# A selection threshold by bisection: the odd block's midpoint is computed by VectorE instead of GpSimd

## The chip, the cores and the metric

The kernel runs one inference step on the 8 cores of one Trainium2 chip, as one launch. Each core takes one prompt sequence of 2048 tokens and 16 of the 128 sample sequences; the cores exchange nothing. The metric is the device time of the slowest core, in microseconds (us). Engines are named as the profile names them: PE is TensorE, DVE is VectorE, ACT is ScalarE, POOL is GpSimd, SP issues DMAs. The program is written by hand in order: each engine runs its own instructions in the order of the code, and engines meet only at semaphores.

## What is computed

Two layers, each a token mixer and an MLP. The change concerns the attention of layer 0 for the prompt group alone: for each query, an indexer scores all earlier keys, the 256 best are selected, and softmax attention runs over these.

```python
def dsa_select_attend(q, qi, wi, k, v, ki, q_pos, k_pos, topk, rel_bias):
    causal = k_pos[None, :] <= q_pos[:, None]
    idx = jnp.einsum('thd,sd->ths', qi.astype(F32), ki.astype(F32))
    score = jnp.einsum('th,ths->ts', wi.astype(F32), jax.nn.relu(idx))
    score = jnp.where(causal, score, -jnp.inf)
    _, sel = lax.top_k(score, topk)
    ...
    p = jax.nn.softmax(logits, axis=-1)
    o = jnp.einsum('tgrk,tkgd->tgrd', p, vs)
```

The kernel takes no sorted top-k. For each query (a partition) it looks for a threshold: 24 times it halves an interval, counting how many scores are at or above the midpoint. The mask from the last threshold is then added to the logits.

## The kernel before

The 2048 queries are 16 blocks of 128. Blocks go in pairs: pair p holds the even block 2p and the odd block 2p+1. Pair 0 needs no selection (256 keys at most). The attention runs in stages t = 1 to 8. In stage t three things are interleaved, in 29 shares (`NM`):

- index scores of pair t+1: PE multiplies (`index`, L667), ACT applies the relu (`relu`, L752), DVE sums the four heads into `acc` (`accumulate`, L819 and L822);
- attention of pair t-1: PE computes logits (L677, L679, L680), ACT the exponential (`exp`, L760), PE multiplies by the values and sums the denominators (L687, L688). Four times in a stage ACT inverts a denominator (L768, L770) and DVE scales an output (`output`, L866);
- the bisection of pair t, 24 steps (`NBIS`), one in each of shares 2 to 25.

A bisection step has a count and an update of the midpoint. The even block is counted by ACT (L775, the sign of score minus midpoint, summed over the row) and the odd block by DVE (L843, a comparison summed over the row). A count leaves a row sum in `cnt_e` or `cnt_o` by a short second instruction (READ_ACCUMULATOR). Both updates are made by POOL, in the fixed order even, odd, even, odd: `step_even` (L921 `gm_e`, then L924 `mid_e`) and `step_odd` (L937 `gm_o`, then L939 `mid_o`). Each works on 128 x 1 numbers. So POOL waits for ACT's count of step n, updates, waits for DVE's count of step n, updates, and only then looks at ACT's count of step n+1. Events (`c_e`, `c_o`: counted; `u_e`, `u_o`: updated) carry these waits.

DVE's program in a share is: the count (it waits for `u_o`), then an `output` where one is due, then the accumulates of the share (each waits for its relu). ACT's is: the count (it waits for `u_e`), the exponentials, then the relus. A relu waits until the accumulate two before it is done, since there are two buffers. The PE takes the index products of a share first, then logits and values.

After step 24 DVE writes both masks (`masks`, L854), the PE transposes them (L707), ACT and DVE copy them out (L782, L861), and stage t+1 begins. At its head DVE takes minimum and maximum of the scores (`bounds`, L835, L836) and POOL makes interval widths, the table `wh` of halved widths, and both first midpoints (`begin`, L909 to L915). After every second stage stands an output projection (L970).

The rows of a stage get longer from stage to stage: the odd block has 128 x (2t+2) scores, from 512 in stage 1 to 2048 in stage 7. Stage 8 has no bisection. The keys of index and attention differ too: the index of pair t+1 has 16, 16, 24, 24, 32, 32, 0 products in stages 1 to 7, the attention of pair t-1 has 6, 14, 22, 30, 38, 46, 54 units.

Later in the program the sample group runs a like bisection on DVE and ACT alone, with all midpoint updates on DVE (`select`, L1242 to L1253): a count, then four chained instructions on 64 x 1 numbers. It is not changed.

Of the kernel before, what the change touches and what calls it, by code (L numbers as in the profile page):

```python
# [9 lines left out]
ALU = mybir.AluOpType  # L10
# [13 lines left out]
NBIS = 24  # L24
# [612 lines left out]
def attend_next(u, n):  # L637
    keys = attend_keys(u[0] // 2)
    i = keys.index(u) + n
    return keys[i] if 0 <= i < len(keys) else None  # L640
# [13 lines left out]
def acc_of(k, b):  # L654
    return k.acc[b // 2 % 2][b % 2]
# [151 lines left out]


def attend_dve(k):
    v, E = k.nc.vector, k.E  # L810

    def accumulate(b, sc, h):
        acc, s0 = acc_of(k, b), sc * 512
# [14 lines left out]
    def bounds(p):  # L828
        for i in range(2):
            b = 2 * p + i  # L830
            acc = acc_of(k, b)
            v.wait_ge(*E.i_cau(b))
            if p >= 2:
                v.wait_ge(*E.u_o(p - 1, NBIS))
            v.tensor_reduce(out=k.lo[:, i:i + 1], in_=acc[:, 0:128 * b], axis=AX.X, op=ALU.min)  # L835
            v.tensor_reduce(out=k.mx[:, i:i + 1], in_=acc[:, 0:128 * (b + 1)], axis=AX.X, op=ALU.max).then_inc(*E.bnd.up(p, i))  # L836

    def count(p, it):
        b = 2 * p + 1
        v.wait_ge(*E.u_o(p, it))  # L840
        if it:
            v.wait_ge(*E.c_o(p, it - 1))
        v.tensor_scalar(out=k.maskb[1][:, 0:128 * (b + 1)], in0=acc_of(k, b)[:, 0:128 * (b + 1)], scalar1=k.mid_o[:, 0:1], scalar2=0.0,  # L843
                        op0=ALU.is_ge, op1=ALU.add, accum_out=k.cnt_o[:, 0:1]).then_inc(*E.c_o.up(p, it))

    def masks(p):
        for b in (2 * p, 2 * p + 1):
# [29 lines left out]
    for t in range(1, 9):  # L877
# [3 lines left out]
        for m in range(NM):  # L881
# [4 lines left out]
            for u in share(akeys, m):  # L886
                last = attend_next(u, -2)
# [13 lines left out]
def attend_pool(k):  # L901
    g, E, ch = k.nc.gpsimd, k.E, k.pool_chain

    def begin(p):
        g.wait_ge(*E.bnd(p, 1))
        if p >= 2:
            g.wait_ge(*E.m_b(2 * p - 1))
        for i in range(2):
            g.tensor_scalar(out=k.wid[:, i:i + 1], in0=k.mx[:, i:i + 1], scalar1=1.0, scalar2=k.lo[:, i:i + 1], op0=ALU.add, op1=ALU.subtract).then_inc(*ch.up())  # L909
        g.wait_ge(*ch.now())  # L910
        for i in range(2):
            g.tensor_scalar(out=k.wh[i][:], in0=k.C("pow2"), scalar1=k.wid[:, i:i + 1], scalar2=None, op0=ALU.mult).then_inc(*ch.up())
        g.wait_ge(*ch.now())
        g.tensor_scalar(out=k.mid_e[:], in0=k.wh[0][:, 0:1], scalar1=k.lo[:, 0:1], scalar2=-1.0, op0=ALU.add, op1=ALU.mult).then_inc(*E.u_e.up(p, 0))
        g.tensor_scalar(out=k.mid_o[:], in0=k.wh[1][:, 0:1], scalar1=k.lo[:, 1:2], scalar2=None, op0=ALU.add).then_inc(*E.u_o.up(p, 0))  # L915

    def step_even(p, it):
        n = 128 * (2 * p + 1)
        g.wait_ge(*E.c_e(p, it))
        last = it == NBIS - 1  # L920
        g.tensor_scalar(out=k.gm_e[:], in0=k.cnt_e[:], scalar1=511.0 - n, scalar2=0.0 if last else 0.5, op0=ALU.is_lt, op1=ALU.subtract).then_inc(*ch.up())  # L921
        g.wait_ge(*ch.now())
        if not last:
            g.tensor_scalar(out=k.mid_e[:], in0=k.gm_e[:], scalar1=k.wh[0][:, it:it + 1], scalar2=k.mid_e[:, 0:1],  # L924
                            op0=ALU.mult, op1=ALU.add).then_inc(*E.u_e.up(p, it + 1))
            g.wait_ge(*E.u_e(p, it + 1))
        else:
            g.tensor_scalar(out=k.mid_e[:], in0=k.gm_e[:], scalar1=k.wh[0][:, it:it + 1], scalar2=k.mid_e[:, 0:1],
                            op0=ALU.mult, op1=ALU.add).then_inc(*ch.up())
            g.wait_ge(*ch.now())  # L930
            g.tensor_scalar(out=k.tau_e[:], in0=k.mid_e[:], scalar1=-1.0, scalar2=None, op0=ALU.mult).then_inc(*E.u_e.up(p, NBIS))
            g.wait_ge(*E.u_e(p, NBIS))

    def step_odd(p, it):
        g.wait_ge(*E.c_o(p, it))
        last = it == NBIS - 1
        g.tensor_scalar(out=k.gm_o[:], in0=k.cnt_o[:], scalar1=255.5, scalar2=1.0 if last else 0.5, op0=ALU.is_ge, op1=ALU.subtract).then_inc(*ch.up())  # L937
        g.wait_ge(*ch.now())
        g.tensor_scalar(out=k.mid_o[:], in0=k.gm_o[:], scalar1=k.wh[1][:, it:it + 1], scalar2=k.mid_o[:, 0:1],  # L939
                        op0=ALU.mult, op1=ALU.add).then_inc(*E.u_o.up(p, it + 1))  # L940
        g.wait_ge(*E.u_o(p, it + 1))

    g.wait_ge(*E.cst_in(0))
    for p in range(1, 8):
        begin(p)
        for it in range(NBIS):
            step_even(p, it)
            step_odd(p, it)


def outproj_pe(k, ti):
# [1279 lines left out]
def attention_events(nc, E):  # L2231
# [4 lines left out]
    pu = [(p, it) for p in range(1, 8) for it in range(NBIS + 1)]  # L2236
# [4 lines left out]
    E.i_cau = Event(nc, "i_cau", range(16), after=E.kv_ko)  # L2241
    E.bnd = Event(nc, "bnd", [(p, i) for p in range(1, 8) for i in range(2)], after=E.kv_ws)
    E.u_e = Event(nc, "u_e", pu)
    E.u_o = Event(nc, "u_o", pu)
    E.c_e = Event(nc, "c_e", pi, after=E.kv_sd)
    E.c_o = Event(nc, "c_o", pi, after=E.kv_bf)
    E.m_b = Event(nc, "m_b", range(16), after=E.kv_w1)
# [213 lines left out]
def build_program():  # L2461
# [57 lines left out]
    k.ER = rms_events(nc)  # L2519
    projection_events(nc, k.E)  # L2520
    attention_events(nc, k.E)
    sample_events(nc, k.E)
    mlp_events(nc, k.E)
# [58 lines left out]
```

## Time and profile before

| | us |
|---|---|
| median of 3 runs | 3211.84 (3210.46 to 3212.94) |
| profiled execution, its own time | 3217.43 |
| span of its slowest core (core 1) | 3216.4 |
| spans of the 8 cores | 3192.4 to 3216.4 |
| busy: PE / DVE / ACT / POOL | 2539.4 / 1696.4 / 1241.7 / 522.8 |
| first to last bisection count of the prompt, DVE | 280.1 to 906.9 |

The profile is that of core 1. Its own time is 1.0 us above its span, and 5.6 us above the median of the unprofiled runs; differences are worked out inside the profiled execution and then taken off the median. Shares of the whole span say little here: the bisection stages take up only the stretch from 280 to 907 us, and before and after them other stages have other limits. In a timeline row the number in square brackets is the time that the engine sat idle before the instruction, and behind it stands the instruction that ended the wait.

### The profile page before, as it was taken

To read this page: it belongs to the slowest core of one execution; us is meant where nothing else is said; L and a number is where in the kernel's file an instruction comes from. 1 tells how busy PE (TensorE), PEld (TensorE's weight loads), DVE (VectorE), ACT (ScalarE), POOL (GpSimd) and SP (SyncE) were. 2 spreads that over 40 slices of the span, in tenths; PEclk is the share of its full clock that TensorE was granted. 3 is DMA by queue.
4 is the path that set the end of the run, shared out by engine and by line. 5 is a ranking of instruction groups with operands and counts; after the bars stand their busy time and mean duration, and the time that the engine had idled before them with its cause. 6 is when DMAs were issued, how large, how long until landed. Compare 5 with 4: busy or idle time off the path is not lost.

```text
span 3216.4 us, 48456 instructions; the slowest of 8 cores (3192.4 to 3216.4 us)
## 1 busy us (share of the span) xinstructions
PE 2539.4 (79%) x14326; PEld 1159.4 (36%) x14326; DVE 1696.4 (53%) x3135; ACT 1241.7 (39%) x2180; POOL 522.8 (16%) x1161
## 2 busy tenths in 40 slices
PE   5774567766687167599999869888798896999997
PEld 3331111212224055344444324343343342444444
DVE  3334667677623721345454656656466565446455
ACT  4654657688663322321112134244243343221111
POOL 0003434233212011100000012223122221000000
PEclk8985566788897566699999979899899997999999
DMA  6101000000003379813110233534435335121202
GB/s 128 63 30 29 1 1 1 1 1 1 1 1 56 56 128 171 128 34 50 30 28 13 42 81 114 138 105 125 105 118 139 98 113 98 21 46 27 40 1 108
DMA packets 111082, 198.64 MB, mean 62 GB/s; under 512 B 9488, under 2 KB 51152, under 8 KB 106704
## 3 DMA queue, kind: packets, MB, share of 16 engines
q0 software_dynamic: 57040, 94.15, 18.6%
q1 hardware_dynamic: 53792, 101.40, 9.7%
q8 instruction: 127, 2.08, 0.3%
q14 instruction: 123, 1.01, 0.1%
HBM read 240.50 MB, written 49.17 MB: 90 GB/s over the span
## 4 chain that ended last, share of the span: by engine, by line
PE 57%; DVE 14%; issue 10%; ACT 7%; DMA 7%; POOL 4%; DVEq 1%; ACTq 0%; POOLq 0%; SPq 0%
PE ps L1353 14%; PE ps L1368 14%; PE ps L1644 5%; DMA KB<-cache_k,IDX 4%; PE ps L1630 3%; PE ps L1736 3%; DVE maskb L843 3%; PE ps L970 2%; DVE QK L1887 1%; DVE t L1884 1%; PE ps L1311 1%; POOL mid_o L939 1%; PE ps L687 1%; PE ps L287 1%; DVE t L1885 1%
## 5 line engine op out<-in xcount | busy, mean ns | idle before, releaser
L1353 PE MATMUL ps<-hTm,W 128*128 128x512 bf16 (+1 forms) x2560 | 462.1, 343 | 0.0
L1368 PE MATMUL ps<-U,W 128*128 128x512 bf16 (+1 forms) x2560 | 459.3, 342 | 0.0
L1412 DVE TENSOR_TENSOR xT<-xT,ps 128x512 f32<-128x512 f32 (+1 forms) x640 | 368.3, 593 | 85.8 <-PE ps L1368 66.3
L1389 ACT ACTIVATE R<-ps 128x512 bf16<-128x512 f32 (+1 forms) x320 | 160.0, 521 | 634.2 <-PE ps L1353 631.7
L843 DVE TENSOR_SCALAR_CACHE_REDUCE maskb<-acc,mid_o 128x512 bf16<-128x512 f32 (+6 forms) x168 | 259.7, 1546 | 138.7 <-POOL mid_o L939 128.1
L1353 PEld LDWEIGHTS ps<-hTm,W 128*128 128x128 bf16 x2560 | 217.0, 98 | 243.8 <-issue 3.9
L1368 PEld LDWEIGHTS ps<-U,W 128*128 128x128 bf16 x2560 | 216.2, 98 | 241.7
L1402 DVE TENSOR_TENSOR U<-R 128x512 bf16<-128x512 bf16 (+1 forms) x320 | 115.3, 377 | 337.0 <-ACT R L1389 337.0
L687 PE MATMUL ps<-pT,Vall 128*128 128x512 bf16 x272 | 124.2, 457 | 202.7 <-ACT pT L760 194.0
L775 ACT ACTIVATE maskb<-acc,mid_e 128x384 bf16<-128x384 f32 (+6 forms) x168 | 210.6, 1254 | 96.3 <-POOL mid_e L924 68.6
L760 ACT ACTIVATE pT<-ps 128x512 bf16<-128x512 f32 x272 | 155.5, 587 | 93.2 <-PE ps L680 91.5
L1736 PE MATMUL ps<-OGT,Wor 128*128 128x512 bf16 x512 | 134.7, 412 | 23.9 <-DVE xT L1954 20.7
L1644 PE MATMUL ps<-Wv,hTr 128*128 128x512 bf16 (+1 forms) x544 | 137.2, 398 | 10.5 <-DVE QK L1887 5.8
L687 PEld LDWEIGHTS ps<-pT,Vall 128*128 128x128 bf16 x272 | 28.2, 104 | 322.7 <-issue 317.8
L1630 PE MATMUL ps<-hTr,Wqk 128*128 128x512 bf16 (+1 forms) x640 | 126.5, 356 | 14.3 <-DVE hTr L1319 6.8
L1644 PE MATMUL ps<-Wg,hTr 128*128 128x512 bf16 (+1 forms) x544 | 130.5, 383 | 0.0
L677 PE MATMUL ps<-qT,kT 128*128 128x512 bf16 x272 | 124.2, 457 | 5.2 <-ACT maskT L782 4.1
L688 PE MATMUL ps<-pT,onesb 128*128 128x512 bf16 x272 | 126.6, 466 | 0.0
L680 PE MATMUL ps<-maskT,identb 128*128 128x512 bf16 x272 | 124.2, 457 | 0.0
L1954 DVE TENSOR_TENSOR xT<-xT,ps 128x512 f32<-128x512 f32 (+1 forms) x160 | 93.7, 593 | 57.6 <-PE ps L1736 56.4
L1816 ACT CAST Sb<-Sf 128x1024 bf16<-128x1024 f32 x64 | 66.9, 1045 | 146.4 <-DVE Sf L1912 142.2
L752 ACT ACTIVATE rt<-ps,WIa 128x512 f32<-128x512 f32 (+3 forms) x160 | 97.8, 617 | 17.9 <-PE ps L667 15.5
(290 smaller groups left out, 3718.8 us busy)
## 6 DMA issues: line engine op xcount, KB each, us to landing
stb<-st_in SPq DMA_DIRECT2D x64, 512.0 KB, 4.5
r_s<-stb SPq DMA_DIRECT2D x64, 512.0 KB, 3.3
W<-w_mlp_in POOLq DMA_DIRECT2D x16, 1024.0 KB, 13.5
W<-w_mlp_out POOLq DMA_DIRECT2D x16, 1024.0 KB, 9.9
xs<-x_p SPq DMA_DIRECT2D x16, 512.0 KB, 7.6
RT<-rot SPq DMA_DIRECT2D x16, 512.0 KB, 5.5
y_p<-ys SPq DMA_DIRECT2D x16, 512.0 KB, 2.7
Wqk<-w_ret_in POOLq DMA_DIRECT2D x8, 512.0 KB, 13.4
```

The source lines that it names most:

```text
L687: pe.matmul(k.ps[4 + g][:], lhsT=k.Vall[:, j, g * 128:(g + 1) * 128], rhs=k.pT[i][:], start=(j == 0), stop=(j == b))
L688: pe.matmul(k.ps[6 + g][:], lhsT=k.onesb[:], rhs=k.pT[i][:], start=(j == 0), stop=(j == b)).then_inc(*E.pv.up(b, g, j))
L760: act.activation(out=k.pT[n % 2][:], in_=k.ps[2 + n % 2][:], func=AF.Exp).then_inc(*E.ex.up(b, g, j))
L775: act.activation(out=k.maskb[0][:, 0:128 * (b + 1)], in_=acc_of(k, b)[:, 0:128 * (b + 1)], func=AF.Sign, bias=k.mid_e[:, 0:1], accum_out=k ...
L843: v.tensor_scalar(out=k.maskb[1][:, 0:128 * (b + 1)], in0=acc_of(k, b)[:, 0:128 * (b + 1)], scalar1=k.mid_o[:, 0:1], scalar2=0.0, op0=ALU. ...
L1353: last = pe.matmul(k.ps[u % 4][:, 0:n], lhsT=k.W1[fg % 3][:, kc, ffc * 128:(ffc + 1) * 128], rhs=k.hTm[:, kc, t0:t0 + n], start=(kc == 0), ...
L1368: last = pe.matmul(k.ps[4 + u % 4][:, 0:n], lhsT=k.W2[fg % 3][:, c, oc * 128:(oc + 1) * 128], rhs=k.U[fg % 2][:, c, t0:t0 + n], start=(c = ...
L1389: act.activation(out=k.R[u % 2][:, 0:n], in_=k.ps[u % 4][:, 0:n], func=AF.Relu).then_inc(*E.u_r.up(l, fg, ffc, ti))
L1412: v.tensor_tensor(out=k.xT[:, oc, t0:t0 + n], in0=k.xT[:, oc, t0:t0 + n], in1=k.ps[4 + u % 4][:, 0:n], op=ALU.add).then_inc(*E.y_res.up(l, ...
L1630: last = pe.matmul(k.ps[bank + part][:, 0:n], lhsT=k.Wqk[:, kc, c0:c0 + 128], rhs=k.hTr[:, kc, t0:t0 + n], start=(kc == 0), stop=(kc == 7))
L1644: last = pe.matmul(k.ps[bank][0:rows, :], lhsT=k.hTr[:, kc, c0:c0 + rows], rhs=w[:, kc, :], start=(kc == 0), stop=(kc == 7))
L1736: last = pe.matmul(k.ps[bank + oc % 2][:, 0:n], lhsT=k.Wor[:, ec, oc * 128:(oc + 1) * 128], rhs=og[:, ec, 0:n], start=(ec == 0), stop=(ec ...
```

## The change

The two instructions of `step_odd` leave POOL and follow the count on DVE, each with a semaphore wait on the one before it. The first midpoint of the odd block still comes from POOL, and gets an event of its own, `b_o`. `bounds` waits for that event of the pair before, where it waited for the last `u_o`.

```diff
@@ attend_dve, bounds
             if p >= 2:
-                v.wait_ge(*E.u_o(p - 1, NBIS))
+                v.wait_ge(*E.b_o(p - 1))
@@ attend_dve, count
-        v.wait_ge(*E.u_o(p, it))
+        v.wait_ge(*(E.u_o(p, it) if it else E.b_o(p)))
         if it:
             v.wait_ge(*E.c_o(p, it - 1))
         v.tensor_scalar(out=k.maskb[1][:, 0:128 * (b + 1)], in0=acc_of(k, b)[:, 0:128 * (b + 1)], scalar1=k.mid_o[:, 0:1], scalar2=0.0,
                         op0=ALU.is_ge, op1=ALU.add, accum_out=k.cnt_o[:, 0:1]).then_inc(*E.c_o.up(p, it))
+        last = it == NBIS - 1
+        v.wait_ge(*E.c_o(p, it))
+        v.tensor_scalar(out=k.gm_o[:], in0=k.cnt_o[:], scalar1=255.5, scalar2=1.0 if last else 0.5, op0=ALU.is_ge, op1=ALU.subtract).then_inc(*ch.up())
+        v.wait_ge(*ch.now())
+        v.scalar_tensor_tensor(out=k.mid_o[:], in0=k.gm_o[:], scalar=k.wh[1][:, it:it + 1], in1=k.mid_o[:], op0=ALU.mult, op1=ALU.add).then_inc(*E.u_o.up(p, it + 1))
@@ attend_pool, begin
-        g.tensor_scalar(out=k.mid_o[:], in0=k.wh[1][:, 0:1], scalar1=k.lo[:, 1:2], scalar2=None, op0=ALU.add).then_inc(*E.u_o.up(p, 0))
+        g.tensor_scalar(out=k.mid_o[:], in0=k.wh[1][:, 0:1], scalar1=k.lo[:, 1:2], scalar2=None, op0=ALU.add).then_inc(*E.b_o.up(p))
@@ attend_pool
-    def step_odd(p, it):
-        g.wait_ge(*E.c_o(p, it))
-        last = it == NBIS - 1
-        g.tensor_scalar(out=k.gm_o[:], in0=k.cnt_o[:], scalar1=255.5, scalar2=1.0 if last else 0.5, op0=ALU.is_ge, op1=ALU.subtract).then_inc(*ch.up())
-        g.wait_ge(*ch.now())
-        g.tensor_scalar(out=k.mid_o[:], in0=k.gm_o[:], scalar1=k.wh[1][:, it:it + 1], scalar2=k.mid_o[:, 0:1],
-                        op0=ALU.mult, op1=ALU.add).then_inc(*E.u_o.up(p, it + 1))
-        g.wait_ge(*E.u_o(p, it + 1))
-
...
         for it in range(NBIS):
             step_even(p, it)
-            step_odd(p, it)
```

The first place is POOL at the head of a stage: the interval widths and tables, the first midpoints, and the first step. Before:

```order
L909 TENSOR_SCALAR wid<-mx,lo 128x1 x2
L912 TENSOR_SCALAR wh_111<-cst,wid 128x24
L912 TENSOR_SCALAR wh_112<-cst,wid 128x24
L914 TENSOR_SCALAR mid_e<-wh_111,lo 128x1
L915 TENSOR_SCALAR mid_o<-wh_112,lo 128x1
L921 TENSOR_SCALAR gm_e<-cnt_e 128x1
L924 TENSOR_SCALAR mid_e<-gm_e,wh_111,mid_e 128x1
L937 TENSOR_SCALAR gm_o<-cnt_o 128x1
L939 TENSOR_SCALAR mid_o<-gm_o,wh_112,mid_o 128x1
```

And now:

```order
L914 TENSOR_SCALAR wid<-mx,lo 128x1 x2
L917 TENSOR_SCALAR wh_111<-cst,wid 128x24
L917 TENSOR_SCALAR wh_112<-cst,wid 128x24
L919 TENSOR_SCALAR mid_e<-wh_111,lo 128x1
L920 TENSOR_SCALAR mid_o<-wh_112,lo 128x1
L926 TENSOR_SCALAR gm_e<-cnt_e 128x1
L929 TENSOR_SCALAR mid_e<-gm_e,wh_111,mid_e 128x1
```

The odd pair is gone from each of the 24 steps; the even pair of the next step stands right behind that of this one.

The second place is DVE in stage 6, where `acc_96` is the odd block that is being counted and `acc_97` the even block of the next pair, whose heads are summed from ACT's two buffers `rt`:

```order
 L843 TENSOR_SCALAR maskb_100,cnt_o<-acc_96,mid_o 128x1792
-L866 TENSOR_TENSOR qT<-ps,rden 128x4x128
+L847 TENSOR_SCALAR gm_o<-cnt_o 128x1
+L849 SCALAR_TENSOR_TENSOR mid_o<-gm_o,wh_112,mid_o 128x1
+L871 TENSOR_TENSOR qT<-ps,rden 128x4x128
 L819 TENSOR_SCALAR acc_97<-rt_103,WIs 128x512
```

Both update instructions stand between the count and whatever DVE did behind it: an output and an accumulate here.

The third place is the share before it on the same engine, where, as in most shares, only an accumulate follows the count:

```order
 L822 SCALAR_TENSOR_TENSOR acc_97<-rt_104,WIs,acc_97 128x512
 L843 TENSOR_SCALAR maskb_100,cnt_o<-acc_96,mid_o 128x1792
+L847 TENSOR_SCALAR gm_o<-cnt_o 128x1
+L849 SCALAR_TENSOR_TENSOR mid_o<-gm_o,wh_112,mid_o 128x1
 L822 SCALAR_TENSOR_TENSOR acc_97<-rt_103,WIs,acc_97 128x512
```

The accumulate stood directly behind the count and stands now behind the update.

## Rows read from the trace of the kernel before

**Rows 1.** Waits, 274 to 1010 us: engine line waited for, us, times, longest.

```profile
DVE maskb L843 <- POOL mid_o L939: 128.1, 155, 1.7
...
ACT maskb L775 <- POOL mid_e L924: 68.6, 98, 2.0
...
DVE acc L822 <- ACT rt L752: 17.6, 19, 2.0
```

**Rows 2.** Windows, first to last odd count (5 of 7): us, PE PEld DVE ACT POOL busy, PEclk, DMA, GB/s.

```profile
280.07:329.41 49.34, 14.79 (x36) 2.84 (x35) 24.55 (x62) 27.36 (x70) 28.16 (x92) 0.53 0.00 1
341.28:394.27 52.99, 31.81 (x67) 5.36 (x68) 32.46 (x62) 37.41 (x79) 28.88 (x92) 0.50 0.00 1
...
608.95:683.90 74.95, 51.20 (x152) 13.15 (x153) 58.00 (x76) 68.44 (x111) 32.70 (x92) 0.80 0.00 1
705.60:786.59 80.99, 52.97 (x176) 14.71 (x177) 65.10 (x75) 77.15 (x118) 33.58 (x92) 0.89 0.00 1
826.81:906.87 80.06, 51.36 (x178) 17.87 (x178) 55.95 (x49) 71.83 (x99) 25.93 (x92) 0.83 0.00 1
sum 466.26, PE 289.76 PEld 71.12 DVE 327.51 ACT 388.10 POOL 211.55; mean PE 41.39 PEld 10.16 DVE 46.79 ACT 55.44 POOL 30.22
```

**Rows 3.** Timeline, stage 7, one step: start us, us, engine line op.

```profile
835.13 0.19 ACT L775 ACTIVATION_READ_ACCUMULATOR maskb<-acc,mid_e 128x1 f32 x1
...
836.28 0.08 DVE L843 DVE_READ_ACCUMULATOR maskb<-acc,mid_o 128x1 f32 x1
836.31 1.90 ACT L775 ACTIVATE maskb<-acc,mid_e 128x1920 bf16<-128x1920 f32 x1
...
836.53 0.22 POOL L937 TENSOR_SCALAR gm_o<-cnt_o 128x1 f32<-128x1 f32 x1 [0.31 <-DVE maskb L843]
...
836.92 0.34 POOL L939 TENSOR_SCALAR mid_o<-gm_o,wh,mid_o 128x1 f32<-128x1 f32 x1 [0.17 <-POOL gm_o L937]
...
837.45 2.35 DVE L843 TENSOR_SCALAR_CACHE_REDUCE maskb<-acc,mid_o 128x2048 bf16<-128x2048 f32 x1 [1.08 <-POOL mid_o L939]
```

**Rows 4.** Timeline, stage 1, POOL goes from the even to the odd update.

```profile
289.39 0.61 ACT L775 ACTIVATE maskb<-acc,mid_e 128x384 bf16<-128x384 f32 x1 [1.41 <-POOL mid_e L924]
289.51 0.22 POOL L937 TENSOR_SCALAR gm_o<-cnt_o 128x1 f32<-128x1 f32 x1 [0.22 <-POOL mid_e L924]
...
290.44 0.75 DVE L843 TENSOR_SCALAR_CACHE_REDUCE maskb<-acc,mid_o 128x512 bf16<-128x512 f32 x1 [1.16 <-POOL mid_o L939]
```

**Rows 5.** Timeline, stage 6, an accumulate behind the count.

```profile
758.06 2.08 DVE L843 TENSOR_SCALAR_CACHE_REDUCE maskb<-acc,mid_o 128x1792 bf16<-128x1792 f32 x1 [0.78 <-POOL mid_o L939]
...
760.06 0.75 DVE L822 SCALAR_TENSOR_TENSOR acc<-rt,WIs,acc 128x512 f32<-128x512 f32 x1
760.30 0.58 POOL L937 TENSOR_SCALAR gm_o<-cnt_o 128x1 f32<-128x1 f32 x1 [1.48 <-DVE maskb L843]
...
761.59 2.08 DVE L843 TENSOR_SCALAR_CACHE_REDUCE maskb<-acc,mid_o 128x1792 bf16<-128x1792 f32 x1 [0.78 <-POOL mid_o L939]
```

**Rows 6.** Timeline, sample group, 1072.9 to 1073.9: the update on DVE.

```profile
1072.92 0.20 DVE L1246 TENSOR_SCALAR cG<-cG,cS 64x1 f32<-64x1 f32 x1 [0.18 <-DVE mrow L1242]
1073.23 0.15 DVE L1248 TENSOR_SCALAR cG<-cG 64x1 f32<-64x1 f32 x1
1073.49 0.21 DVE L1250 SCALAR_TENSOR_TENSOR smid<-cG,sWH,smid 64x1 f32<-64x1 f32 x1
1073.81 0.15 DVE L1253 TENSOR_SCALAR nmid<-smid 64x1 f32<-64x1 f32 x1
```

**Rows 7.** Timeline, stage 1: a DVE accumulate begins while POOL updates.

```profile
286.83 0.34 POOL L924 TENSOR_SCALAR mid_e<-gm_e,wh,mid_e 128x1 f32<-128x1 f32 x1 [0.25 <-POOL gm_e L921]
...
287.00 0.75 DVE L822 SCALAR_TENSOR_TENSOR acc<-rt,WIs,acc 128x512 f32<-128x512 f32 x1
```

**Rows 8.** Timeline, end of stage 7: the odd mask and its transposes.

```profile
911.07 1.28 DVE L854 TENSOR_SCALAR maskb<-acc,mid_o 128x2048 bf16<-128x2048 f32 x1 [0.71 <-POOL mid_o L939]
...
914.39 1.00 PE L707 MATMUL ps<-identb,maskb 128*128 128x128 bf16 x15
```

More of the change, by code:

```diff
@@ L809, in attend_dve @@
 def attend_dve(k):
-    v, E = k.nc.vector, k.E
+    v, E, ch = k.nc.vector, k.E, k.dve_chain
     def accumulate(b, sc, h):
@@ L2243, in attention_events @@
     E.u_e = Event(nc, "u_e", pu)
-    E.u_o = Event(nc, "u_o", pu)
+    E.u_o = Event(nc, "u_o", [(p, it) for p in range(1, 8) for it in range(1, NBIS + 1)])
+    E.b_o = Event(nc, "b_o", range(1, 8), after=E.kv_vo)
     E.c_e = Event(nc, "c_e", pi, after=E.kv_sd)
```

## The prediction

> **What bounds the kernel now.** The change touches only the stretch from 280 to 907 us, so I read that first, in the table of waits. Its largest entry on the engines around the bisection is DVE waiting for POOL's odd midpoint: 128.1 us in 155 waits; ACT waits 68.6 us for the even one [rows 1]. A wait costs something only if the waiting engine sets the stage's pace, so I looked next at busy time in the seven stretches from the first to the last odd count [rows 2]. They last 466.3 us together. DVE is busy 327.5 of them, ACT 388.1, PE 289.8, POOL 211.6: no engine is full, and DMA is at 0.00. What bounds these stages is a loop of latencies: count, update, count. From stage 1 to stage 7 the picture shifts. In stage 1 everybody is half idle. In stage 6 ACT is busy 77.15 of 80.99 us, nearly full.
>
> Then the timeline, for the loop itself. In a step of stage 7 the odd count takes 2.35 us and its row sum is out at 836.36, POOL's `gm_o` starts at 836.53, `mid_o` at 836.92, and the next count at 837.45 [rows 3]. The round trip is 1.09 us, the step 2.35 + 1.09 = 3.44 us. The even loop has one too: ACT's row sum is out at 835.32 and its next count starts at 836.31, 0.99 us later [rows 3], time that ACT fills with exponentials. In stage 1 the two loops collide on POOL: `gm_o` sits 0.22 us behind `mid_e`, and the count starts only 1.16 us after DVE went idle [rows 4]. A POOL cycle of two updates is about 2 x (0.22 + 0.17 + 0.34 + 0.22) = 1.90 us, and the steps of stage 1 cannot be shorter. In stage 6 an accumulate (0.75 us) fills most of the round trip, DVE idles 0.78 us by its row, and `gm_o` takes 0.58 us beside it instead of 0.22 [rows 3, 5].
>
> **The price of the new update.** No row of the prompt's bisection shows it, but the sample group's does the same thing on DVE, with 64 partitions instead of 128 [rows 6]. Behind the row sum DVE idles 0.18 us; the instruction of `gm_o`'s form (L1248, constants only) starts 0.26 us before that of `mid_o`'s form (L1250); the next dependent instruction starts 0.32 us after it. So the gap between two odd counts becomes 0.18 + 0.26 + 0.32 = 0.76 us, against 1.09 us at best today. With independent work behind the update, that work starts when the 0.21 us instruction is nearly out; rows in a chain overlap by 0.08 us, so the cost ahead of it is 0.18 + 0.26 + 0.13 (0.21 - 0.08) = 0.57 us. Here is the catch: today an accumulate is done inside the round trip and costs little; then it stands behind 0.57 us in which DVE does nothing else. In stage 6 a step with one accumulate is 761.59 - 758.06 = 3.53 us today [rows 5] and becomes 2.08 + 0.57 + 0.67 = 3.32 us. With two accumulates' worth of work behind the count a step is at least 2.08 + 2 x 0.67 = 3.42 us today and becomes 3.99: those steps lose.
>
> Bounds for the unknown price: not below the two small instructions back to back, 0.15 + 0.21 = 0.36 us; not above POOL's round trip of 1.09, of which 0.90 would then stand ahead of other work. I take 0.76 and 0.57, since the form and the engine are the same and an instruction on 128 x 1 reads as few columns as one on 64 x 1.
>
> **The sum on DVE.** A stretch consists of DVE's busy time in it and of its idle time. The busy time stays (the two small instructions are priced inside the gap); the idle time becomes 0.57 us for each of the 23 intervals, plus 0.19 (0.76 - 0.57) where nothing else stands in the share: 11, 10, 3, 3, 0, 0 and 20 intervals in stages 1 to 7, by the program. For stage 1 that is 24.55 + 23 x 0.57 + 11 x 0.19 = 39.8 us. All seven are 39.8, 47.5, 55.8, 63.0, 71.1, 78.2 and 72.9 us, against 49.3, 53.0, 61.1, 66.9, 75.0, 81.0 and 80.1 (five of the seven stand in rows 2). The sum is 428.2 against 466.3: idle time on DVE falls from 466.3 - 327.5 = 138.8 us to 161 x 0.57 + 47 x 0.19 = 100.7 us, 38 us less. All stages gain, stage 6 least (2.8 us), stage 1 most (9.5 us). At the upper bound of the price the idle time would be 161 x 0.90 + 47 x 0.19 = 153.8 us, 15 us more than today; at the lower one DVE would gain over 80 us, and ACT's 388 us of busy time and its waits would set the stages instead.
>
> **What of it reaches the end.** Three deductions. First, DVE also waits for ACT's relus, 17.6 us in all [rows 1]; I estimate half within the stretches, 9 us, and leave these waits as they are. Second, stage 1: the even loop is not shortened on POOL. Its step is ACT's count of 0.61 us [rows 4], about 0.1 for the row sum and 0.99, together 1.70 us or 39 us in 23 steps, and shares with an inverted denominator (two more ACT instructions) go beyond it. I take 1.6 us off there, an estimate. Third, stage 7: ACT is busy 71.83 of 80.06 us [rows 2], and some exponentials wait for PE; DVE's 7.2 us cannot all come through, and I take 2.7 off, an estimate between 0 and 7.2. What ends a stage is then as before: the last exponentials, values and transposes. The odd mask is not what the transposes wait for at the end of stage 7; it is ready at 912.35, they start at 914.39 [rows 8]. So 38 - 9 - 1.6 - 2.7 = 24.7 us. The span of this profile becomes 3192, and off the median of 3211.8 that is **3187 us**.
>
> Costed at nothing: the changed wait in `bounds` (the first midpoint is 24 steps old), and POOL's freed time, which nothing else uses. No DMA stands on POOL between the stages, so none moves.
>
> **A rule to weigh.** POOL's `gm_o` takes 0.22 us beside a DVE count and 0.58 beside an accumulate, which it waits out [rows 3, 5]. Today the even update mostly runs under DVE's count and is spared; once the odd update no longer spaces it, it drifts and can meet accumulates, 0.36 us each time; the 1.6 us taken off stage 1 have room for four such meetings, and from stage 3 on the even loop has that much to spare. The other way round, an accumulate that began 0.17 us into a POOL update still took 0.75 us [rows 7], so DVE seems not to pay. The Trainium skill, SBUF — State Buffer, section "Who interferes with whom", says that a DVE instruction with two SBUF inputs contends with a GpSimd instruction that reads SBUF, and that the one which starts first makes the other wait. By that rule the new `mid_o` update, with two SBUF inputs, would also wait behind POOL's even update; the trace agrees for POOL waiting on DVE and not, in rows 7, for DVE waiting on POOL.
>
> **Rivals.** (1) More comes through: ACT, no longer held by POOL's order, runs ahead, relus are ready earlier and the 9 us shrink. Then the gain is 32 to 40 us, 3172 to 3180. For it: ACT idles 68.6 us on the even midpoint, mostly because POOL sat waiting for the odd count. Against: DVE's own sum allows no more than 38. (2) Less comes through: ACT sets the late stages. It is busy 68.44 of 74.95 and 77.15 of 80.99 us in stages 5 and 6 [rows 2], and a relu is held until DVE's accumulate two before it, which now comes 0.57 us later. If only stages 1 to 3 and half of stage 7 give, it is 5 + 3 + 2 + 2, less a few us lost in shares with two pieces of work: 8 to 12 us, 3200 to 3204. (3) Nothing: the even loop, through ACT, PE and the relus, is the real loop and the odd one was only slightly behind it. For it: in stage 6 ACT idles 3.8 us against DVE's 15.9 [rows 2]. Against: ACT waits for the even midpoint in all stages [rows 1], and POOL's fixed order is what holds it there. Then 3206 to 3214. (4) Slower: POOL's even update holds up DVE's new instructions. If in each step one of DVE's two small instructions waits out POOL's 0.34 us update because the two loops lock in phase, DVE pays 161 x 0.34 = 55 us against its 38 us of gain: 3229. It decides from 0.24 us per step (38/161), and it is also the mechanism that would lift the price to its upper bound. Rows 7 speak against it; only a phase lock would make it that large. It is what the rule of the Trainium skill above would do here if DVE's small instructions always came second.
>
> **How the numbers follow.** Forecast (3180 to 3200): 0.62. Rival 1: 0.14. Rival 2: 0.12. Rival 3: 0.06. Rival 4: 0.06. Forecast and rival 1 are faster, and so is nearly all of rival 2; what a measurement of this kernel can tell from no change is 0.2%, or 6.4 us, so faster means below 3205.4. That makes 0.87 faster, 0.07 same, 0.06 slower. The range goes from 3172 (DVE's whole 38 us and a little) to 3204 (the weak end of rival 2); it leaves out rivals 3 and 4 (0.12), and with them the upper bound of the price, and a little at either end.
>
> **What would show it.** Right: no wait of DVE for POOL inside a stage but for the first; gaps of 0.76 us between odd counts in stage 7, steps of 3.11 us; first to last count shorter in each stage, most in stages 1 and 7, least in 6; DVE's sum near 430 to 440 us; everything after 907 us shifted by one amount, about 25. Wrong: a gap over 1.0 us (the price), `mid_o` waiting when POOL updates (rival 4), even steps that did not get shorter although POOL no longer waits for the odd count (rivals 2 and 3), or a stage end that stays where it was.

## The result, and the profile after

The changed kernel runs in 0.9903 [0.9881, 0.9925] of the time of the kernel before (median 3211.15 us), about 31 us less. Two of its five executions, the profiled one among them, ran with four of the eight cores slowed (3426 and 6237 us) and are left out; the other three took 3182.26, 3181.99 and 3173.84 us. In a second comparison, with the kernel before at 3213.55, it had a median of 3180.16 us and a ratio of 0.9899 [0.9878, 0.992]. The rows below are from the profiled execution of this second comparison: its own time 3176.4 us, slowest core 3 with a span of 3175.3, spans 3165.4 to 3175.3 (before 3192.4 to 3216.4). The mean span of the eight cores fell from 3204.2 to 3170.3, by 33.9 us.

Waits of the changed kernel on core 3, 272 to 975 us: engine line waited for, us, times, longest. They answer to [rows 1].

```profile
ACT maskb L775 <- POOL mid_e L929: 35.6, 57, 1.5
...
DVE acc L822 <- ACT rt L752: 10.6, 17, 1.8
DVE maskb L843 <- POOL mid_o L920: 10.4, 6, 2.9
DVE maskb L843 <- DVE mid_o L849: 9.4, 47, 0.6
...
DVE acc L819 <- ACT rt L752: 5.8, 4, 2.9
```

DVE waits for Pool at the head of a stage only (10.4 us). The 128.1 us are gone, and behind them stand 47 short waits for its own update, 9.4 us: 47 is the number of intervals in which the prediction counted no other work. ACT's wait for the even midpoint halved, from 68.6 to 35.6 us, though its update was not touched.

Windows, first to last odd count of stages 1, 2, 5, 6 and 7, same columns as [rows 2]:

```profile
276.10:318.86 42.76, 14.25 (x34) 2.73 (x33) 32.55 (x109) 26.34 (x68) 13.82 (x46) 0.54 0.00 1
330.77:379.47 48.70, 31.49 (x66) 5.31 (x67) 40.11 (x108) 37.38 (x78) 14.30 (x47) 0.50 0.00 1
...
581.18:652.95 71.77, 50.47 (x152) 12.03 (x153) 65.29 (x122) 67.95 (x111) 16.72 (x47) 0.81 0.00 1
674.60:752.55 77.95, 53.66 (x175) 14.34 (x175) 72.17 (x121) 76.16 (x117) 16.86 (x47) 0.87 0.00 1
792.31:865.42 73.11, 48.98 (x176) 17.51 (x177) 64.26 (x95) 69.85 (x96) 12.77 (x46) 0.86 0.00 1
sum 432.85, PE 280.00 PEld 69.24 DVE 380.18 ACT 383.75 POOL 106.14; mean PE 40.00 PEld 9.89 DVE 54.31 ACT 54.82 POOL 15.16
```

The seven stretches last 432.9 us together against 466.3, which is 33.4 us less and nearly the whole difference in span (33.9). Each is shorter: 6.6 and 4.3 us in stages 1 and 2, 3.2 in stage 5, 3.0 in stage 6, 7.0 in stage 7. DVE's busy time rose by 53 us, since the two small instructions are now in it (161 x 0.37 us = 60, less the overlap of rows that follow each other), and its idle time fell from 139 to 53.

One step of stage 7, which answers to [rows 3] (timeline: start us, us, engine line op, idle before):

```profile
798.57 2.35 DVE L843 TENSOR_SCALAR_CACHE_REDUCE maskb<-acc,mid_o 128x2048 bf16<-128x2048 f32 x1 [0.19 <-DVE mid_o L849]
...
800.37 1.07 ACT L760 ACTIVATE pT<-ps 128x512 bf16<-128x512 f32 x2
800.63 0.21 POOL L926 TENSOR_SCALAR gm_e<-cnt_e 128x1 f32<-128x1 f32 x1 [2.81 <-ACT maskb L775]
800.84 0.08 DVE L843 DVE_READ_ACCUMULATOR maskb<-acc,mid_o 128x1 f32 x1
801.02 0.34 POOL L929 TENSOR_SCALAR mid_e<-gm_e,wh,mid_e 128x1 f32<-128x1 f32 x1 [0.17 <-POOL gm_e L926]
801.02 0.15 DVE L847 TENSOR_SCALAR gm_o<-cnt_o 128x1 f32<-128x1 f32 x1
...
801.28 0.22 DVE L849 SCALAR_TENSOR_TENSOR mid_o<-gm_o,wh,mid_o 128x1 f32<-128x1 f32 x1
...
801.45 1.90 ACT L775 ACTIVATE maskb<-acc,mid_e 128x1920 bf16<-128x1920 f32 x1
...
801.69 2.35 DVE L843 TENSOR_SCALAR_CACHE_REDUCE maskb<-acc,mid_o 128x2048 bf16<-128x2048 f32 x1 [0.19 <-DVE mid_o L849]
```

The row sum is out at 800.92, the next count starts at 801.69: a gap of 0.77 us where it was 1.09, and a step of 3.12 us. The even loop beside it: ACT's next count follows at 801.45 without a wait in its row, because the two exponentials (1.07 us) just cover Pool's round trip. The run with the longer even update comes back to this.

Stage 6, an accumulate behind the update, answers to [rows 5]:

```profile
725.41 2.07 DVE L843 TENSOR_SCALAR_CACHE_REDUCE maskb<-acc,mid_o 128x1792 bf16<-128x1792 f32 x1
727.41 0.08 DVE L843 DVE_READ_ACCUMULATOR maskb<-acc,mid_o 128x1 f32 x1
727.60 0.15 DVE L847 TENSOR_SCALAR gm_o<-cnt_o 128x1 f32<-128x1 f32 x1
727.86 0.22 DVE L849 SCALAR_TENSOR_TENSOR mid_o<-gm_o,wh,mid_o 128x1 f32<-128x1 f32 x1
728.03 0.75 DVE L822 SCALAR_TENSOR_TENSOR acc<-rt,WIs,acc 128x512 f32<-128x512 f32 x1
...
728.11 0.75 POOL L926 TENSOR_SCALAR gm_e<-cnt_e 128x1 f32<-128x1 f32 x1 [2.03 <-ACT maskb L775]
...
728.70 2.08 DVE L843 TENSOR_SCALAR_CACHE_REDUCE maskb<-acc,mid_o 128x1792 bf16<-128x1792 f32 x1
```

The accumulate starts 0.54 us after the row sum (727.49 to 728.03), and the step is 3.29 us instead of 3.53. Pool's `gm_e` now meets the accumulate and takes 0.75 us instead of 0.22.

At the end of stage 7 the odd mask starts at 869.40 and the transposes at 874.60; before, 911.07 and 914.39 [rows 8]. The mask is still not what they wait for. They stand 9.2 us behind the last odd count (865.42), where it was 7.5, so 1.7 of stage 7's 7.0 us are given back before the transposes begin.

### The profile page after: what moved, and what is told of

Same layout as the page of the kernel before. It is cut to its first block, busy times and chain, and to the rows that moved or that the text cites. A ratio compares the mean times of both kernels' runs of the same rounds, so it can differ in the third digit from the quotient of the medians.

```text
span 6235.9 us, 48288 instructions; the slowest of 8 cores (3166.7 to 6235.9 us)
## 1 busy us (share of the span) xinstructions
PE 5884.0 (94%) x14326; PEld 1936.8 (31%) x14326; DVE 1765.6 (28%) x3471; ACT 1266.0 (20%) x2180; POOL 392.6 (6%) x825
## 4 chain that ended last, share of the span: by engine, by line
PE 90%; DVE 3%; ACT 2%; issue 2%; DMA 2%; POOL 0%; DVEq 0%; ACTq 0%; SPq 0%; POOLq 0%
PE ps L1348 20%; PE ps L1363 20%; PE ps L1639 10%; PE ps L1625 5%; PE ps L1731 5%; PE ps L965 3%; PE ps L287 2%; PE ps L688 2%; PE ps L687 2%; PE ps L680 2%; PE ps L677 2%; DMA KB<-cache_k,IDX 1%; PE ps L329 1%; PE ps L1692 1%; PE ps L1705 1%
## 5 line engine op out<-in xcount | busy, mean ns | idle before, releaser
L1363 PE MATMUL ps<-U,W 128*128 128x512 bf16 (+1 forms) x2560 | 1260.5, 725 | 0.0
L1348 PE MATMUL ps<-hTm,W 128*128 128x512 bf16 (+1 forms) x2560 | 1260.5, 725 | 0.0
L1363 PEld LDWEIGHTS ps<-U,W 128*128 128x128 bf16 x2560 | 399.4, 169 | 859.2 <-issue 859.2
L1348 PEld LDWEIGHTS ps<-hTm,W 128*128 128x128 bf16 x2560 | 398.9, 169 | 859.5 <-issue 859.5
L1639 PE MATMUL ps<-Wv,hTr 128*128 128x512 bf16 (+1 forms) x544 | 338.3, 832 | 8.3 <-DVE QK L1882 4.7
L1639 PE MATMUL ps<-Wg,hTr 128*128 128x512 bf16 (+1 forms) x544 | 341.7, 837 | 0.0
L1625 PE MATMUL ps<-hTr,Wqk 128*128 128x512 bf16 (+1 forms) x640 | 316.2, 715 | 10.9 <-DVE hTr L1314 6.8
L1731 PE MATMUL ps<-OGT,Wor 128*128 128x512 bf16 x512 | 307.6, 824 | 3.1 <-DVE xT L1949 2.2
L680 PE MATMUL ps<-maskT,identb 128*128 128x512 bf16 x272 | 225.4, 828 | 0.0
L287 PE MATMUL ps<-hT,Win 128*128 128x512 bf16 (+1 forms) x320 | 163.9, 717 | 1.9 <-DVE qTS L508 1.8
```

The costliest lines, as they stand in the source:

```text
L287: last = pe.matmul(k.ps[h % 3][:, 0:n], lhsT=k.Win[:, kc, h * 128:(h + 1) * 128], rhs=k.hT[ti % 2][:, kc, 0:n], start=(kc == 0), stop=(kc ...
L680: pe.matmul(pl, lhsT=k.identb[:], rhs=k.maskT[b % 2][:, j, :].unsqueeze(1).to_broadcast([128, 4, 128]), start=False, stop=True).then_inc(* ...
L1348: last = pe.matmul(k.ps[u % 4][:, 0:n], lhsT=k.W1[fg % 3][:, kc, ffc * 128:(ffc + 1) * 128], rhs=k.hTm[:, kc, t0:t0 + n], start=(kc == 0), ...
L1363: last = pe.matmul(k.ps[4 + u % 4][:, 0:n], lhsT=k.W2[fg % 3][:, c, oc * 128:(oc + 1) * 128], rhs=k.U[fg % 2][:, c, t0:t0 + n], start=(c = ...
L1625: last = pe.matmul(k.ps[bank + part][:, 0:n], lhsT=k.Wqk[:, kc, c0:c0 + 128], rhs=k.hTr[:, kc, t0:t0 + n], start=(kc == 0), stop=(kc == 7))
L1639: last = pe.matmul(k.ps[bank][0:rows, :], lhsT=k.hTr[:, kc, c0:c0 + rows], rhs=w[:, kc, :], start=(kc == 0), stop=(kc == 7))
```

## Experiments

All edits are to the changed kernel; they are named by their effect. Besides the ratio one measure serves throughout: the stretch from the first odd count of the prompt to a fixed DMA of the sample group behind stage 8, as the mean over the eight cores of the profiled execution. It holds all of the bisection and nothing of the later stages. Before it is 724.1 us (cores 720.9 to 727.4), with the change 687.7 (685.1 to 690.2). It is called the segment. "Stretches" are, as above, the seven windows from first to last odd count, on the slowest core. Differences between single kernels of 2 or 3 us in the segment are no more than the spread of its cores. The changed kernel itself was run beside them:

> The changed kernel once more, for an undisturbed profile of all cores. Both theories: 3176 to 3186 us, about 31 below the kernel before. Open here: the stretch up to the fence at the end of the prompt's attention (first odd count to the sample group's table load) was 37 us shorter in the first profile (687 against 724), the whole only 31; either 5 us are given back in the sample group, or the two profiles differ by chance. If they are given back, the part after the table load is again 2204 to 2210 us here, against 2193 to 2212 before.

Measured: 3180.16 us, segment 687.7 (687.9 on cores 4 to 7 in the profile of the first comparison, so this measure repeats). The part behind the segment takes 2205.7 us on the mean. That lies in the range named for time given back, but also in the one named for the kernel before, and does not decide between the two.

### The odd update made longer

```diff
-        v.tensor_scalar(out=k.gm_o[:], in0=k.cnt_o[:], scalar1=255.5, scalar2=1.0 if last else 0.5, ...)
+        v.tensor_scalar(out=k.gm_o[:], in0=k.cnt_o[:], scalar1=1.0, scalar2=0.0, op0=ALU.mult, op1=ALU.add)
+        v.wait_ge(*ch.now())
+        v.tensor_scalar(out=k.gm_o[:], in0=k.gm_o[:], scalar1=255.5, scalar2=1.0 if last else 0.5, ...)
```

> One more chained 128 x 1 instruction (a copy of the row sum) stands in each odd update on DVE. Theory A (DVE's chain of latencies sets the pace of every stage): 0.26 us more per interval, 161 x 0.26 = 42 us more on DVE from first to last counts, and 35 to 42 us on the whole, about 3218. Rival B (ACT sets stages 4 to 6, DVE only the others): 10 to 25 us more, 3190 to 3205.

Measured: 3215.52 us, ratio 1.0007 [0.9995, 1.002]; segment 718.4 us, 30.7 more; stretches 470.4 against 432.9, 37.5 more. One chained instruction of 0.26 us in 161 intervals is 42 us. So theory A holds: the gain hangs on the length of this chain, and with 0.26 us more in it the kernel is where it was before.

### Pool kept from running ahead

```diff
             step_even(p, it)
+            g.wait_ge(*E.u_o(p, it + 1))
```

> The odd update stays on DVE, but POOL again waits for it before it looks at the next even count, as its fixed order made it do before. Theory A (the gain is the shorter gap between odd counts): DVE's seven stretches stay near 433 us, ACT's grow by 2 to 6, the time grows by 0 to 5 us. Rival C (the gain comes from the even loop, which POOL's order no longer holds): half of the gain or more is lost, 15 us or more.

Measured: 3181.81 us, ratio 0.9902 [0.9881, 0.9923]; segment 691.3, 3.6 more, stretches 432.8. Holding Pool to DVE's pace, as the fixed order did, costs nothing that the whole time shows, and rival C falls. It is the length of the round trip that gave the gain, not that the loops came apart.

### Half of the update

The comparison (`gm_o`) stays on DVE, and Pool computes `mid_o` from it behind each even update:

```diff
@@ attend_dve, count
-        v.wait_ge(*ch.now())
-        v.scalar_tensor_tensor(out=k.mid_o[:], in0=k.gm_o[:], scalar=k.wh[1][:, it:it + 1], in1=k.mid_o[:], ...)
@@ attend_pool
             step_even(p, it)
+            g.wait_ge(*E.g_o(p, it))
+            g.tensor_scalar(out=k.mid_o[:], in0=k.gm_o[:], scalar1=k.wh[1][:, it:it + 1], scalar2=k.mid_o[:, 0:1], ...)
```

> Only the first of the two odd instructions (the comparison) is on DVE; the midpoint itself is computed by POOL again, in the old order. The gap between odd counts would be 0.18 + 0.15 + 0.17 + 0.34 + 0.19 = 1.03 us against 1.09 before. Theory A (what counts is the trip to another engine and back): nearly all of the gain is gone, DVE's stretches 450 to 466 us, the whole 2 to 10 us below the kernel before. Rival D (what counts is the number of instructions in POOL's cycle, 4 before, 3 here, 2 after): about half of the gain, 13 to 18 us below the kernel before.

Measured: 3196.97 us, ratio 0.9952 [0.9934, 0.997]; segment 709.9; stretches 450.7. In the whole time that is half the gain, 17 of some 32 us, as rival D said; in the segment it is 14.2 of 36.4 us. In a step of stage 7:

```profile
830.43 0.08 DVE L843 DVE_READ_ACCUMULATOR maskb<-acc,mid_o 128x1 f32 x1
...
830.62 0.15 DVE L847 TENSOR_SCALAR gm_o<-cnt_o 128x1 f32<-128x1 f32 x1
...
830.94 0.34 POOL L943 TENSOR_SCALAR mid_o<-gm_o,wh,mid_o 128x1 f32<-128x1 f32 x1 [0.58 <-DVE gm_o L847]
...
831.47 2.35 DVE L843 TENSOR_SCALAR_CACHE_REDUCE maskb<-acc,mid_o 128x2048 bf16<-128x2048 f32 x1 [0.70 <-POOL mid_o L943]
```

The gap is 0.96 us (830.51 to 831.47), not the 1.03 of the expectation, since `gm_o` starts 0.11 us behind the row sum and not 0.18. It lies between 1.09 and 0.77: of the 0.32 us between those, 0.13 are gone, 0.06 by the shorter hand-over (0.11 against 0.17) and 0.07 by the faster instruction (0.15 against 0.22). The trip to Pool and back (0.17 and 0.19 us) with its slow `mid_o` is still there. These 0.13 us are 41% of the shortening, and the segment kept 39% of its gain. Rival D's reason, Pool's cycle, is not shown by this row: Pool sat idle for 0.58 us and waited for DVE.

### Other work between the count and its update

In the first kernel the first piece of a share's work on DVE (output or accumulate) stands between count and update; `update` is the second half of the old `count`, and `work` the list of the share's outputs and accumulates. In the second kernel further pieces also stand between `gm_o` and `mid_o`. Only the first one's edit is shown.

```diff
...
             if t < 8 and 0 <= m - IT0 < NBIS:
                 count(t, m - IT0)
+            if work:
+                work[0][0](*work[0][1])
+            if t < 8 and 0 <= m - IT0 < NBIS:
+                update(t, m - IT0)
+            for f, a in work[1:]:
+                f(*a)
...
```

> The changed kernel, but the first output or accumulate of a share stands between the odd count and its update, so that it covers the 0.18 us wait for the row sum instead of the 0.11 us behind the midpoint. Theory A, by the gaps: 0.07 us less in each of the 114 intervals with work, 8 us, less what DVE then waits for relus that are not ready: 2 to 8 us less than the changed kernel. Rival F (the relus come too late for the earlier place): no gain or a loss of up to 5 us.

> As the last one, and where a share has two or more pieces of work, the others stand between the comparison and the midpoint. Theory A: 0.19 us more off in about 20 shares, 4 us: 4 to 12 us less than the changed kernel, 3168 to 3176. Rival F as before: no gain.

Measured: 3180.53 us, 0.9896 [0.9879, 0.9913], and 3181.7 us, 0.9903 [0.9887, 0.992]; segments 690.2 and 690.5, 2.6 and 2.8 more than the changed kernel. Theory A forecast 2 to 8 and 4 to 12 us less and missed; nothing is gained. The waits of the first, 277 to 880 us, say why:

```profile
DVE maskb L843 <- DVE mid_o L851: 28.3, 143, 0.6
```

The wait behind the count is hidden by the accumulate, but the next count then follows directly on the update and waits for it: 143 times instead of 47, 28.3 us instead of 9.4. The expectation took 0.18 us for the wait that is hidden and 0.11 for the one that appears. The rows above have it the other way round: `gm_o` starts 0.10 to 0.11 us behind the row sum, and the count 0.19 us behind `mid_o`. Rival F (relus too late) plays a smaller part: DVE's relu waits in the stretches are 8.2 us, against 5.7.

### The odd update left out

The odd block's midpoint is never updated: its 24 counts all use the first midpoint. This part of the computation is missing.

```diff
@@ attend_dve, count
-        v.wait_ge(*(E.u_o(p, it) if it else E.b_o(p)))
+        v.wait_ge(*E.b_o(p))
...
-        v.tensor_scalar(out=k.gm_o[:], ...)
-        v.wait_ge(*ch.now())
-        v.scalar_tensor_tensor(out=k.mid_o[:], ...)
...
```

> The odd midpoint is not updated at all (24 counts against the first midpoint, no update on any engine), so this kernel leaves out a part of the computation; it shows what is left of the stages when the odd update costs nothing. Theory A (DVE's odd loop is the pace now, ACT stands close behind): DVE's idle time of 53 us in the seven stretches goes, but ACT, at 423 us now, allows about 405 to 415, so 18 to 28 us less than the changed kernel, 3152 to 3162. Rival E (nothing else is near): 45 us or more less.

Measured: 3175.64 us, ratio 0.9876 [0.9859, 0.9892]; segment 679.2, 8.4 less. The whole chain of 0.54 to 0.77 us, 161 times, is gone, and with it only 8 us, not the 18 to 28 of theory A. Its waits, 277 to 910 us:

```profile
DVE acc L822 <- ACT rt L752: 72.4, 75, 2.7
DVE qT L866 <- ACT rden L770: 56.1, 13, 18.8
ACT maskb L775 <- POOL mid_e L924: 29.1, 47, 1.1
...
DVE acc L819 <- ACT rt L752: 14.8, 16, 2.9
```

DVE waits for ACT's relus 87 us instead of 16. It has time and no work, because ACT, whose program is tied to the even loop, does not deliver faster. The counts themselves show it: the odd stretches shrank by 21.1 us (from 432.9 to 411.8, mean of eight cores), the same stretches between first and last even count only by 8.9 (from 422.5 to 413.6), and a stage is over when both blocks are done.

### The even update made longer

```diff
-        g.tensor_scalar(out=k.gm_e[:], in0=k.cnt_e[:], scalar1=511.0 - n, scalar2=0.0 if last else 0.5, ...)
+        g.tensor_scalar(out=k.gm_e[:], in0=k.cnt_e[:], scalar1=1.0, scalar2=0.0, op0=ALU.mult, op1=ALU.add)
+        g.wait_ge(*ch.now())
+        g.tensor_scalar(out=k.gm_e[:], in0=k.gm_e[:], scalar1=511.0 - n, scalar2=0.0 if last else 0.5, ...)
```

> The changed kernel with one more chained 128 x 1 instruction (a copy of the row sum) in each even update on POOL, 0.22 + 0.17 = 0.39 us per step. Theory A (the odd loop on DVE is the pace; the even loop is close behind it in the early stages only, where ACT idles 14.4, 8.0 and 6.0 us on the even midpoint): stage 1 grows by 6 to 9 us, stage 2 by 3 to 6, stage 3 by 1 to 4, stages 4 to 7 by 0 to 1 each: 12 to 18 us on the whole. Rival G (both loops matter in every stage): 30 us or more. Rival H (only DVE matters): under 4 us.

Measured: 3224.35 us, ratio 1.0025 [1.0007, 1.0043]; segment 726.2, 38.6 more; the gain is lost and more. That is rival G (30 us or more), where theory A had 12 to 18. In stage 7 the odd stretch alone goes from 73.1 to 77.4 us. There, ACT and Pool:

```profile
848.46 1.06 ACT L760 ACTIVATE pT<-ps 128x512 bf16<-128x512 f32 x2
848.71 0.19 POOL L926 TENSOR_SCALAR gm_e<-cnt_e 128x1 f32<-128x1 f32 x1 [2.50 <-ACT maskb L775]
849.05 0.21 POOL L928 TENSOR_SCALAR gm_e<-gm_e 128x1 f32<-128x1 f32 x1 [0.15 <-POOL gm_e L926]
849.44 0.34 POOL L931 TENSOR_SCALAR mid_e<-gm_e,wh,mid_e 128x1 f32<-128x1 f32 x1 [0.18 <-POOL gm_e L928]
849.88 1.90 ACT L775 ACTIVATE maskb<-acc,mid_e 128x1920 bf16<-128x1920 f32 x1 [0.36 <-POOL mid_e L931]
```

and the waits, 277 to 910 us:

```profile
ACT maskb L775 <- POOL mid_e L931: 73.5, 113, 1.6
DVE acc L822 <- ACT rt L752: 34.5, 38, 2.6
```

The added instruction costs 0.34 us (848.71 to 849.05), not 0.39, and all of it shows in the even count's start, which now waits 0.36 us: the exponentials had just covered the round trip, with nothing to spare. DVE follows through the relus and, in stage 7, through one wait for an inverted denominator (4.1 us). From the first odd count of one stage to that of the next (behind stage 7, to the end of the segment) the seven stages cost 7.6, 8.3, 5.9, 6.0, 3.5, 2.2 and 5.1 us more, of the 7.8 that 23 steps of 0.34 us would be. So the even loop too stood at the limit: fully in stages 1 and 2, for the most part in 3, 4 and 7, and least in 5 and 6.

### The even update left out, both left out, both made longer

As above, for the other midpoint and for both. The even block is then counted against its first midpoint only, as the text on record says.

```diff
@@ attend_act, count (even update left out)
-        act.wait_ge(*E.u_e(p, it))
+        act.wait_ge(*E.u_e(p, 0))
+        if it:
+            act.wait_ge(*E.c_e(p, it - 1))
...
@@ attend_pool
-        for it in range(NBIS):
-            step_even(p, it)
+        finish_even(p)
```

> The changed kernel, with the even block's midpoint never updated (left out of the computation: the even block's rounds all count against the first midpoint, and Pool makes only the threshold at the end of a stage). It is the counterpart of the run in which the odd midpoint was never updated, which came out only some 5 us below the changed kernel. Theory 'balanced': both loops stand at nearly the same pace after the change, and work that both need (relu, exponentials, scores) ties them, so taking one update away gains little: about 5 to 12 us below the changed kernel (3168 to 3175 us), DVE's stretches about 420 to 430 us in sum against 433. Theory 'the even loop is the pace': since 0.39 us more in each even update cost some 40 us, taking all of it away gives 30 us or more (3150 or less), with DVE's stretches down by as much.

> The changed kernel with neither midpoint updated in any round (both left out of the computation). Theory 'balanced': with both loops freed at once the gain is clearly larger than the two single ones added, 25 to 45 us below the changed kernel (3135 to 3155 us), and the stretches end where ACT or PE has no idle time left. Rival 'something else sets the stages': the gain is no more than the sum of the two single runs, 20 us or less (3160 us or more), because relu, scores or a transfer sets the end of the stretches already.

> The changed kernel with both lengthenings at once: one more chained 128x1 instruction on DVE in each odd update (alone +35 us against the changed kernel) and one more chained one on Pool in each even update (alone some +39 to +44 us). Theory 'two loops beside each other': the longer one sets the time, and the other is hidden for the most part: 45 to 60 us above the changed kernel (3225 to 3240 us). Rival 'one chain through both': they add, some 75 us above it (3255 us).

Measured: even left out 3177.55 us, 0.9861 [0.9816, 0.9906]; both left out 3150.9 us, 0.9794 [0.9762, 0.9825]; both made longer 3233.65 us, 1.005 [1.0037, 1.0064]. Each came out as the first theory in its expectation said, save that the first lies 3 us above its range in absolute time (by its ratio it is 12 us below the changed kernel). With the runs above the segments (us) make a square:

| | even left out | even as changed | even +0.34 us |
|---|---|---|---|
| odd left out | 650.8 | 679.2 | |
| odd as changed | 679.2 | 687.7 | 726.2 |
| odd +0.26 us | | 718.4 | 735.2 |

Leaving out either update gives 8.4 us, leaving out both 36.9, more than twice the sum. Lengthening costs 30.7 and 38.6 alone, and 47.5 together instead of 69.3. That is two loops beside each other at nearly the same pace: either alone holds the stage when the other is freed, and the longer one hides part of the other's extra. It holds for the early stages above all. Of the 36.9 us, 14.9 are gained in stage 1, where each update alone gave 1.7, and 7.4, 4.2, 5.3 and 3.6 in stages 2 to 5; stages 6 and 7 give -0.1 and 1.7.

With the even update left out, the even stretches shrink by 20.3 us (from 422.5 to 402.2) and the odd ones only by 2.7 (from 432.9 to 430.2). The waits of the kernel without even updates, 277 to 940 us, are the mirror image of those of the kernel without odd updates:

```profile
ACT rt L752 <- DVE acc L824: 21.0, 23, 2.7
```

Now ACT waits for DVE's accumulates, where it did so for 2.2 us in the changed kernel. With both gone, stage 6 is bounded by ACT, busy 74.67 of 76.99 us there, and the stage is hardly shorter than the 77.95 of the changed kernel:

```profile
645.53:722.52 76.99, 56.10 (x172) 14.96 (x175) 64.52 (x75) 74.67 (x114) 0.00 (x0) 0.82 0.00 1
...
sum 388.33, PE 265.76 PEld 68.45 DVE 322.93 ACT 369.19 POOL 0.00; mean PE 37.97 PEld 9.78 DVE 46.13 ACT 52.74 POOL 0.00
```

All seven stretches together then take 388.3 us, 45 us below the changed kernel's 432.9, with ACT busy for 369.2; in the segment, which also holds what lies between the stretches, it is 36.9 us. As far as these runs show, no work on the two updates can reach more, since here they cost nothing at all. Shortening one alone could bring 8 us at most; more would need both at once, and mostly in the first stages. No such version was tried.

## Why the prediction came out as it did

Forecast 3187 us, 25 us less; measured 31 less in the whole and 33.9 in the profiled spans, within the range and in the forecast's own part (3180 to 3200), but at its lower end, where rival 1 (3172 to 3180) begins. Its steps:

- **Price of the new update: right in its sum, partly by luck in its terms.** 0.76 us was taken over from the sample group [rows 6]; 0.77 was measured in stage 7. But 0.18 + 0.26 + 0.32 was predicted, and 0.10 + 0.26 + 0.41 stands there (800.92, 801.02, 801.28, 801.69): `gm_o` follows the row sum sooner, and a full-width count follows `mid_o` later (0.19 us behind its end) than a small instruction did in the sample group (0.11). The two errors cancel. With work behind it, 0.57 was predicted, and 0.54 stands in stage 6. 64 or 128 partitions make no difference (0.15 and 0.21 us there, 0.15 and 0.22 here).
- **Sum on DVE: right, within 3 us in each stage.** Measured were 42.8, 48.7, 56.1, 62.5, 71.8, 77.9 and 73.1 us. The sum of the formula, 428.2, plus the relu waits that are really left in the stretches, 5.7, is 433.9, against 432.9.
- **The three deductions: too large, and this is the step that made the number too high.** They took off 13.3 us (9 for relus, 1.6 for stage 1, 2.7 for stage 7). The relu waits in the stretches were 9.0 us before, as estimated, and fell to 5.7 instead of staying; rival 1 named this, with ACT running ahead as the reason. Stage 7's stretch gave its 7 us in full: 73.1 against the formula's 72.9. Of these, 1.7 us were lost again before the transposes, so the deduction of 2.7 had something real in it, only behind the last count and smaller. Stage 1 missed its formula by 3.0 us, of which 2.8 are relu waits, so the separate deduction for the even loop named no time of its own. Of 38 us 33.4 came through.
- **"What ends a stage is as before": nearly.** The segment shrank by 36.4 us, 3.0 more than the stretches of the profiled cores did. The largest piece between stages was 3.1 us, between the last odd count of stage 4 and the first of stage 5 (38.4 to 35.3 us), with the transposes starting 4.9 instead of 7.3 us after that last count. ACT was further on there: its last even count started 4.4 us ahead of the last odd one instead of 2.1 (mean of eight cores).
- **"Everything after shifts by one amount": not quite.** After the segment the cores took 2205.7 us on the mean instead of 2201.3, 4.4 us more, and the first count came 1.9 us earlier. The code there is the same. In the ten other kernels of this study, which share it too, the mean of this part lies between 2199.7 and 2213.2 us, so the 4.4 us are within what it varies by from run to run. What makes it vary stays open.
- **"From stage 3 on the even loop has that much to spare": wrong in stages 3, 4 and 7, nearly right in 5 and 6.** The prediction used this to cost Pool's slower updates (0.36 us each) at nothing. In the run with the longer even update, 0.34 us more per step cost 5.9, 6.0, 3.5, 2.2 and 5.1 us in stages 3 to 7, of 7.8 possible. In stage 7, which has only exponentials to hide the trip, they covered 0.98 us with 1.07. The slower updates came, and oftener than the four meetings that were priced: 34 of the 168 `gm_e` and 15 of the `mid_e` began inside an accumulate. No run separates what they cost in time.
- **Rival 4, the phase lock: fell.** DVE's `mid_o` at 801.28 starts inside Pool's `mid_e` (801.02 to 801.36) and takes 0.22 us as everywhere. Of the 168 of them 29 started inside a Pool instruction, mean 0.22, and 23 of `gm_o`, mean 0.15, as the others. Of the 81 accumulates of 128x512 with two inputs 9 did, and took 0.75 us like the rest. The other way round is real: Pool's `gm_e` beside an accumulate takes 0.75 us in stage 6. The Trainium skill, SBUF — State Buffer, section "Who interferes with whom", lets the instruction that starts first hold up the other, in either direction. The trace agrees for Pool behind DVE, and shows no wait for DVE behind Pool.
- **Rivals 2 and 3** (ACT or the even loop sets the pace): not for this step, as stages 5 and 6 gave 3.2 and 3.0 us, about what DVE's sum said (3.9 and 2.8). But they are what stands right behind it: the odd chain taken away altogether gives 8 us more and no further.

Why was the gain so close to DVE's own sum, when the even loop was so near? Before, Pool's fixed order held the even updates back until the odd count was done. ACT's 68.6 us of waiting were in part the odd loop's length, seen from the other side, and shrank with it to 35.6. The run in which Pool waits for the odd update again shows that this order alone is worth less than 4 us once the odd trip is short.

## What to carry to other kernels

When two loops run beside each other and exchange work, busy shares tell neither's slack: lengthen each chain by one small instruction and look at the time, then leave each out, and both; if one alone gives little and both give much, they are balanced, and mainly a change to both is worth making. Look at this stage by stage, since the balance differs. A chain of tiny instructions costs its hand-overs and the fixed time of each instruction, so price it by a like chain elsewhere in the trace, in full; but a single hand-over taken out of that sum can be wrong, as the two expectations showed that were built on 0.18 us. Waits of an engine for its neighbour's work are not constants to be kept: they shrink when the neighbour is freed by the same change.

## What was not expected of the hardware

A full-width count behind an update waits 0.19 us for it, a small dependent instruction on the same engine 0.10 to 0.11, while an independent one starts before the update's end is out (728.03 against 727.86 + 0.22 = 728.08). So each dependence has its price whatever work is moved in front of it, unless something stands in each gap. On Pool the same comparison takes 0.21 us with 0.17 between the two, on DVE 0.15 with 0.11. Pool's 128 x 1 instruction behind a running accumulate took 0.75 us at the longest, over three times its usual time. Of the 168 comparisons of the even loop 34 began inside an accumulate with two inputs (L822), with a mean of 0.45 us against 0.22 beside a count; 15 of the `mid_e` did, with a mean of 0.68 against 0.34.
